# The forget gate's cumulative sum of a hybrid GLA and retention decoder, from a VectorE scan to TensorE matmuls

**Profiler page.** How to read it: one execution, slowest core, us unless ns; L and a number is a source line. 1 busy time by engine, 2 the same in 40 slices (tenths; PEclk the granted TensorE clock), 3 DMA queues, 4 the chain that set the end, 5 groups by cost and what they waited for, 6 DMA issues and landing times.

```text
span 1795.6 us, 26696 instructions
## 1 busy us (share of the span) xinstructions
PE 1752.0 (98%) x10250; PEld 1416.0 (79%) x10250; DVE 918.1 (51%) x2319; ACT 721.6 (40%) x1403; POOL 846.9 (47%) x657
## 2 busy tenths in 40 slices
PE   4999999999999999999999999999999999999996
PEld 3777888878788887888877778777887888878885
DVE  4644435665364453554544535557555555564454
ACT  3523245342453344442452424534245343453333
POOL 2435344464354544454434543546435564464543
PEclk8999999999999999999999999999999999999998
DMA  4322246533342244422443224364243422352232
GB/s 136 129 63 81 83 145 206 144 106 107 122 160 71 83 140 133 133 78 76 147 144 97 73 77 143 118 213 133 77 141 117 142 82 83 129 191 79 86 106 100
DMA packets 98463, 209.82 MB, mean 117 GB/s; under 512 B 12832, under 2 KB 15136, under 8 KB 98336
## 3 DMA queue, kind: packets, MB, share of 16 engines
q10 hardware_dynamic: 73728, 134.25, 23.2%
q1 hardware_dynamic: 24608, 73.87, 12.9%
HBM read 186.19 MB, written 21.89 MB: 116 GB/s over the span
## 4 chain that ended last, share of the span: by engine, by line
PE 91%; ACT 2%; POOL 2%; DMA 2%; issue 2%; DVE 1%; SPq 0%; ACTq 0%; POOLq 0%
PE bank L592 74%; PE bank L760 3%; PE bank L764 2%; PE bank L775 2%; PE bank L739 2%; POOL w_lo L255 2%; PE bank L325 2%; PE bank L601 2%; PE bank L798 2%; DMA w_stage<-in_w_slots 1%; PE bank L555 1%; PE bank L722 1%; PE bank L814 1%; PE bank L612 1%; ACT w_hi L248 0%
## 5 line engine op out<-in xcount | busy, mean ns | idle before, releaser
L255 POOL TENSOR_TENSOR w_lo<-w_stage,w_hi 128x512 fp32r<-128x512 f32 x252 | 345.9, 1389 | 403.3 <-ACT w_hi L248 403.3
L255 POOL TENSOR_TENSOR w_lo<-ss,w_hi 128x512 fp32r<-128x512 f32 x208 | 275.5, 1335 | 326.0 <-ACT w_hi L248 326.0
L592 PE MATMUL bank<-h_hi,w_hi 128*128 128x512 f32 x1024 | 416.3, 407 | 4.6 <-ACT region L928 4.6
L592 PE MATMUL bank<-h_lo,w_hi 128*128 128x512 f32 x1024 | 401.9, 393 | 0.0
L592 PE MATMUL bank<-h_hi,w_lo 128*128 128x512 f32 x1024 | 401.6, 392 | 0.0
L248 ACT ACTIVATE w_hi<-w_stage 128x512 fp32r<-128x512 f32 x252 | 149.1, 625 | 463.3 <-PE bank L592 294.2
L592 PEld LDWEIGHTS bank<-h_hi,w_hi 128*128 128x128 f32 x1024 | 193.3, 189 | 60.1 <-issue 17.6
L592 PEld LDWEIGHTS bank<-h_hi,w_lo 128*128 128x128 f32 x1024 | 193.2, 189 | 42.4
L592 PEld LDWEIGHTS bank<-h_lo,w_hi 128*128 128x128 f32 x1024 | 193.6, 189 | 39.0 <-issue 1.9
L592 PE MATMUL bank<-w_hi,m_hi 128*128 128x512 f32 x512 | 204.7, 400 | 0.0
L592 PE MATMUL bank<-w_hi,h_hi 128*128 128x512 f32 x512 | 203.1, 397 | 1.6 <-DVE region L1392 1.6
(11 more groups left out here) (187 smaller groups left out, 2386.1 us busy)
## 6 DMA issues: line engine op xcount, KB each, us to landing
w_stage<-in_w_slots ACTq DMA_DIRECT2D x252, 256.0 KB, 2.8
ss<-in_w_slots ACTq DMA_DIRECT2D x208, 256.0 KB, 2.9
v_b<-in_w_slots ACTq DMA_DIRECT2D x52, 256.0 KB, 2.9
xn<-in_x_prompt SPq DMA_DIRECT2D x20, 512.0 KB, 4.2
region<-in_x_prompt SPq DMA_DIRECT2D x16, 512.0 KB, 3.8
out_acts<-region SPq DMA_DIRECT2D x16, 512.0 KB, 3.5
xn<-out_acts SPq DMA_DIRECT2D x16, 512.0 KB, 5.0
region<-out_acts SPq DMA_DIRECT2D x16, 512.0 KB, 3.5
```

The lines of the kernel that those rows point to most:

```text
L255: pool.tensor_tensor(w_lo[:, r, c], stage(h), w_hi[:, r, c].bitcast(f32), ALU.subtract).then_inc(lo_done, 1)
L592: i = pe.matmul(P[q][:, :], x, y, start=(s == 0 and kk == 0 and c == 0), stop=(s == 3 and kk == 1 and c == 2), skip_group_check=True)
```

**Timings so far.**

| what | before |
|---|---|
| time, median of 3 | 1794.76 us (1793.92 to 1797.36) |
| the profiled execution's own time | 1797.36 us |
| its span in the profile | 1795.6 us |
| PE (TensorE matmul) busy | 1752.0 us, 98% |
| PEld (weight load, beside PE) busy | 1416.0 us, 79% |
| DVE (VectorE) busy | 918.1 us, 51% |
| ACT (ScalarE) busy | 721.6 us, 40% |
| POOL (GpSimd) busy | 846.9 us, 47% |
| chain that ended last | PE 91%, ACT 2%, POOL 2%, DMA 2%, issue 2%, DVE 1% |
| granted TensorE clock, mean | 0.992 |

**Reference program.**

```python
la = (jax.nn.log_sigmoid(glr @ gla_w2 + gla_b) / GLA_GATE_TAU).reshape(B, T, GLA_HEADS, GLA_DK)

def step(s, xs):                      # one chunk of the prompt
    qc, kc, vc, lc = xs
    b = jnp.cumsum(lc, axis=2)
    qd = qc * jnp.exp(b)
    kd = kc * jnp.exp(-b)
    att = jnp.where(mask, jnp.einsum('bhtk,bhsk->bhts', qd, kd), 0.0)
    o = jnp.einsum('bhts,bhsv->bhtv', att, vc) + jnp.einsum('bhtk,bhkv->bhtv', qd, s)
    b_last = b[:, :, -1:, :]
    s_new = (jnp.exp(b_last[:, :, 0, :])[..., None] * s
             + jnp.einsum('bhsk,bhsv->bhkv', kc * jnp.exp(b_last - b), vc))
    return s_new, o
```

**Patch.** The gate's product is computed with tokens on the partitions (`la` becomes `[token, tile, 256 features]`). The scan, and the two small scalings behind it on VectorE, are replaced by a matmul of each tile and half of the features with a constant 128x128 matrix `cum`, which sums up to each token, subtracts the sum up to the middle of the chunk and divides by TAU; the column of the middle holds that sum itself. The results go to ATT and OB. ScalarE takes the exponentials from there, 512 columns at once with no bias, and writes ones over the middle columns. Key transposes and scores now wait until ScalarE has read these banks. The state's update is issued tile by tile into the first half of ST, where it had been issued for two tiles at once into both halves.

```diff
-        la = sb("la", [128, 2, BLK])
+        la = sb("la", [128, TPB, 256])
-        keep = sb("keep", [128, BLK])
-        nb = sb("nb", [128, 2, 2, TPB])
+        cum = sb("cum", [128, 128])
...
@@ sync
                 sp.wait_ge(st_ps.sem, st_ps.at(n, 8))
-                sp.wait_ge(o_ps.sem, o_ps.at(n, 8))
...
@@ tensor: keys_natural and scores
-                            pe.wait_ge(la_sb.sem, la_sb.at(n, 1))
+                            pe.wait_ge(em_sb.sem, em_sb.at(n, 1))
...
-                            pe.wait_ge(la_sb.sem, la_sb.at(n, 2))
+                            pe.wait_ge(em_sb.sem, em_sb.at(n, 2))
...
@@ tensor: state_update
-                        pe.wait_ge(v_sb.sem, v_sb.at(n, 4 * g + t + 1))
                         for p in range(2):
                             for hh in range(2):
-                                h, r, c = 2 * p + hh, slice(64 * hh, 64 * hh + 64), 256 * (t % 2) + 128 * p
-                                i = pe.matmul(ST[r, c:c + 128], k_n[:, t, 64 * h:64 * h + 64], v_n[:, t, 128 * h:128 * h + 128], start=True, stop=True)
+                                h, r = 2 * p + hh, slice(64 * hh, 64 * hh + 64)
+                                i = pe.matmul(ST[r, 128 * p:128 * p + 128], k_n[:, t, 64 * h:64 * h + 64], v_n[:, t, 128 * h:128 * h + 128], start=True, stop=True)
...
@@ tensor: after slot 1, after slot 4
-                                pe.matmul(dst[:, :], w2b[:, 128 * hf:128 * hf + 128], lr_t[:, :], start=True, stop=True).then_inc(gate_x.sem, 1)
+                                for t2 in range(2):
+                                    t = 2 * hf + t2
+                                    i = pe.matmul(dst[:, 256 * t2:256 * t2 + 256], lr_t[:, TOK * t:TOK * t + TOK], w2b[:, :], start=True, stop=True)
+                                i.then_inc(gate_x.sem, 1)
+                        if w == 4:
+                            for p, dst in ((0, ATT), (1, OB)):
+                                pe.wait_ge(la_sb.sem, la_sb.at(n, 2))
+                                for t in range(TPB):
+                                    i = pe.matmul(dst[:, TOK * t:TOK * t + TOK], la[:, t, 128 * p:128 * p + 128], cum[:, :], start=True, stop=True)
+                                i.then_inc(cum_b.sem, 1)
...
-                            if t in (1, 3):
+                            if 1 <= t <= TPB:
                                 state_update(g, t - 1)
-                                state_update(g, t)
...
@@ scalar
-                        if w in (5, 6):
-                            p = 6 - w
-                            act.wait_ge(nb_sb.sem, nb_sb.at(n, p + 1))
-                            if p == 0 and n > NBLK * (DEPTH - 1):
-                                act.wait_ge(yw_sb.sem, yw_sb.at((n - 1) % NBLK, 4))
-                            for sgn in range(2):
-                                for t in range(TPB):
-                                    c = slice(TOK * t, TOK * t + TOK)
-                                    i = nc.scalar.activation(ex[:, p, sgn, c], la[:, p, c], ACT.Exp, scale=(1.0 - 2.0 * sgn) / TAU, bias=nb[:, p, sgn, t:t + 1])
-                            i.then_inc(ex_sb.sem, 1)
-                            nc.scalar.activation(em[:, :, p, 0], la[:, p, MID:BLK:TOK], ACT.Exp, scale=1.0 / TAU).then_inc(em_sb.sem, 1)
+                        if w == 6:
+                            for p, src in ((0, ATT), (1, OB)):
+                                act.wait_ge(cum_b.sem, cum_b.at(n, p + 1))
+                                if p == 0 and n > NBLK * (DEPTH - 1):
+                                    act.wait_ge(yw_sb.sem, yw_sb.at((n - 1) % NBLK, 4))
+                                for sgn in range(2):
+                                    nc.scalar.activation(ex[:, p, sgn, :], src[:, :], ACT.Exp, scale=1.0 - 2.0 * sgn).then_inc(ex_sb.sem, 1)
+                                nc.scalar.activation(em[:, :, p, 0], src[:, MID:BLK:TOK], ACT.Exp).then_inc(em_sb.sem, 1)
+                            for p in range(2):
+
+                                act.wait_ge(ex_sb.sem, ex_sb.at(n, 2 * p + 2))
+                                nc.scalar.activation(ex[:, p, :, MID:BLK:TOK], half[:, 0:2 * TPB].rearrange("p (a b) -> p a b", a=2), ACT.Exp, scale=0.0).then_inc(ex_one.sem, 1)
...
@@ vector: state
-                        vec.wait_ge(st_ps.sem, st_ps.at(n, 4 * g + t // 2 * 2 + 2))
-                        if t % 2 == 1:
-                            vec.wait_ge(o_ps.sem, o_ps.at(n, 4 * g + t + 1))
-                        st = ST[:, 256 * (t % 2):256 * (t % 2) + 256]
+                        vec.wait_ge(st_ps.sem, st_ps.at(n, 4 * g + t + 1))
...
@@ vector: w in (3, 4)
-                            vec.scalar_tensor_tensor(la[:, hf, :], (ATT, OB)[hf][:, :], 0.0, tmp[:, hf, :], ALU.min, ALU.subtract).then_inc(la_sb.sem, 1)
-                            vec.wait_ge(la_sb.sem, la_sb.at(n, hf + 1))
-                            vec.tensor_tensor_scan(la[:, hf, :], keep[:, :], la[:, hf, :], 0.0, ALU.mult, ALU.add).then_inc(scan_sb.sem, 1)
-                            vec.wait_ge(scan_sb.sem, scan_sb.at(n, hf + 1))
-                            for sgn in range(2):
-                                i = vec.tensor_scalar(nb[:, hf, sgn, :], la[:, hf, MID:BLK:TOK], (2.0 * sgn - 1.0) / TAU, None, ALU.mult)
-                            i.then_inc(nb_sb.sem, 1)
+                            vec.scalar_tensor_tensor(la[:, 2 * hf:2 * hf + 2, :].rearrange("p a n -> p (a n)"), (ATT, OB)[hf][:, :], 0.0, tmp[:, hf, :],
+                                                     ALU.min, ALU.subtract).then_inc(la_sb.sem, 1)
...
@@ constants
-    keep = np.broadcast_to((np.arange(BLK) % TOK != 0).astype(np.float32), (128, BLK))
+    cum = (((s_ <= t_).astype(np.float32) - (s_ <= MID)) / TAU).astype(np.float32)
+    cum[:, MID] = ((s_ <= MID) / TAU)[:, 0]
```

More of the change, by code:

```diff
@@ L171, in build @@
         proj = Count(sem("proj"), 24)
-        gate_x = Count(sem("gate_x"), 2)
+        gate_x, cum_b = Count(sem("gate_x"), 2), Count(sem("cum_b"), 2)
         kn_ps, kn_sb = Count(sem("kn_ps"), 4), Count(sem("kn_sb"), 4)
@@ L175, in build @@
         ht_ps = Count(sem("ht_ps"), 8)
-        lr_sb, gate_l, ex_sb, em_sb = Count(sem("lr_sb"), 1), Count(sem("gate_l"), 6), Count(sem("ex_sb"), 2), Count(sem("em_sb"), 2)
-        scan_sb, nb_sb = Count(sem("scan_sb"), 2), Count(sem("nb_sb"), 2)
+        lr_sb, gate_l, ex_sb, em_sb, ex_one = Count(sem("lr_sb"), 1), Count(sem("gate_l"), 6), Count(sem("ex_sb"), 4), Count(sem("em_sb"), 2), Count(sem("ex_one"), 2)
         k_raw, v_sb, g_tanh, o_sb = Count(sem("k_raw"), 2), Count(sem("v_sb"), 8), Count(sem("g_tanh"), 8), Count(sem("o_sb"), 8)
@@ L387, in _ @@
             load_nw(0)
-            for dst, name in ((ident, "ident"), (xs, "x_sample"), (keep, "keep"), (rmask, "rmask"), (kdec, "kdec"), (qdec, "qdec"),
+            for dst, name in ((ident, "ident"), (xs, "x_sample"), (cum, "cum"), (rmask, "rmask"), (kdec, "kdec"), (qdec, "qdec"),
                               (small, "small"), (gsum, "gsum"), (fin4, "fin4"), (bias_row, "bias_row")):
@@ L1255, in state @@
                                 c = slice(128 * p, 128 * p + 128)
-                                i = vec.scalar_tensor_tensor(s_ret[:, c], s_ret[:, c], small[:, 6 + p:7 + p], st[:, c], ALU.mult, ALU.add)
+                                i = vec.scalar_tensor_tensor(s_ret[:, c], s_ret[:, c], small[:, 6 + p:7 + p], ST[:, c], ALU.mult, ALU.add)
                             i.then_inc(sret_sb.sem, 1)
@@ L1259, in state @@
                         vec.wait_ge(sgla_sb.sem, sgla_sb.at(n, 1 + 2 * t))
-                        vec.tensor_tensor(s_gla[:, :], st, s_mid[:, :], ALU.add).then_inc(sgla_sb.sem, 1)
+                        vec.tensor_tensor(s_gla[:, :], ST[:, 0:256], s_mid[:, :], ALU.add).then_inc(sgla_sb.sem, 1)
                         vec.wait_ge(sgla_sb.sem, sgla_sb.at(n, 2 + 2 * t))
@@ L1376, in body @@
                         if w == 8:
-                            vec.wait_ge(ex_sb.sem, ex_sb.at(n, 2))
+                            vec.wait_ge(ex_one.sem, ex_one.at(n, 2))
                             vec.wait_ge(em_sb.sem, em_sb.at(n, 2))
@@ L1544 @@
         state_gla=state_in(f["state_gla"], np.arange(64)), state_ret=state_in(f["state_ret"], perm),
-        w_slots=slots, par=par, nw_all=nw_all, w2b=w2b, wg=wg, bias_row=bias_row, rope=rope, small=small, keep=keep, rmask=rmask, kdec=kdec, qdec=qdec,
+        w_slots=slots, par=par, nw_all=nw_all, w2b=w2b, wg=wg, bias_row=bias_row, rope=rope, small=small, cum=cum, rmask=rmask, kdec=kdec, qdec=qdec,
         ident=np.eye(128, dtype=np.float32), gsum=gsum, fin4=by_group(np.broadcast_to(f["final_norm_w"], (DECB, D))),
```

**Forecast.** The prediction took TensorE to bound the kernel where the change acts. It added 14.2 us for the cumulative sum and 0.5 us for weight changes to 1794.8 us, giving 1809.5 us, range 1806 to 1813.5 us.

**Effect.** The edit cost 0.61% of the run time.

| what | before | after |
|---|---|---|
| time, median of 4 | 1794.34 us (1792.85 to 1797.36) | 1805.62 us (1805.28 to 1806.18) |
| ratio after / before | | 1.0061, 95% interval 1.0043 to 1.0079 |
| span of the profiled execution | 1795.6 us | 1806.6 us |
| granted TensorE clock, mean | 0.992 | 0.995 |

A forecast was written before the change was run, and what follows sets the result against it.

The forecast's parts named there:

- That TensorE sets the time: Whole kernel: TensorE is busy 98% of the span, so work taken off VectorE and ScalarE gives back almost nothing.
- The price of the cumulative sum, 14.2 us: Cumulative sum on TensorE: eight 128-column float32 matmuls a block, 64 in all at 0.22 us each, add 14.2 us.
- The 0.5 us for the gate's extra weights: Gate: four 256-column matmuls stream as many columns as two of 512; extra weight changes add an estimated 0.5 us in all.
- That nothing waits for the sum's input or for the exponentials: After slot 4, `la` is ready before TensorE needs it; the exponentials should fit before key transposes after slot 7.
- That splitting the state's update adds none: State's update on TensorE: splitting it moves work and adds none.
- That the added work is paid for in full: TensorE's total: 14.2 and 0.5 us added whole to 1794.8 us, giving 1809.5 us; chance of slower 0.93.
- the wait of TensorE for ScalarE, 4.6 us: Projections, all eight blocks: 4.6 us, removed only in the faster case (1789.5 us, chance of faster 0.04) by relieved ScalarE and VectorE.

**Why the prediction was right in its direction and wrong in its size.**

The change puts new matmuls on TensorE, which has no room, and takes work off VectorE and ScalarE, which had plenty. The measured time is 1805.62 us after 1794.34 us, 11.3 us more; the prediction said 14.7 us more (1809.5 us, with 1806 to 1813.5 us as its range). The main cause of the slowdown is TensorE's added work, 18.0 us in eight blocks, less 6.5 us won back in two blocks, nearly all of it from a wait that TensorE already had and from slow matmuls behind that wait. Matmuls of the same kind and number as the added ones, put into the kernel before with nothing else of the change but the split of the state's update, made it 1807.94 us. The prediction failed in two steps: it put the split of the state's update at nothing, and it let all added work lengthen the time.

**That TensorE sets the time: right.** It is 98% busy before and after. VectorE lost 48 us of busy time and ScalarE 20 us, and that moved the time little, as the prediction said: a kernel with the old VectorE and ScalarE work and only TensorE's additions was 0.8 us longer than the changed one from the second of the eight blocks of 512 tokens to the last, and 2.3 us longer by the medians.

**The price of the cumulative sum, 14.2 us: right within 0.4 us. The 0.5 us for the gate's extra weights: not needed.** Eight 128-column float32 matmuls, added alone to the kernel before, lengthened an undisturbed block (the third, fourth, seventh and eighth, which hold no wait of the kind below) by 1.83 us, 14.6 us in all. The gate's matmuls took 1.73 us a block after 1.72, so the halved columns cost nothing.

**That nothing waits for the sum's input or for the exponentials: right.** In the second block the second half of `la` was written at 284.90 us and used at 292.20 us, and TensorE's list of waits after the change has no entry for `la` or for the exponentials.

**That splitting the state's update adds none: wrong, by 3.4 us.** The matmuls are the same, but they come in eight batches a block instead of four. Two tiles together took 1.02 us in the chain that ended last, one alone 0.59 us. Put alone into the kernel before, the split lengthened undisturbed blocks by 0.42 to 0.43 us and the time from 1794.79 to 1798.38 us (ratio 1.0016, interval 1.0007 to 1.0025). Four more batches for 0.43 us make 0.11 us for each. What in a batch costs that, the switch to matmuls on 64 of the array's 128 columns and back or the one half of ST that all batches now share, the runs do not separate. The prediction counted matmuls and left out batches.

**That the added work is paid for in full: wrong, by 6.5 us, and this decided the miss.** The prediction added up the new matmuls with no term for work that falls into time already lost. It saw the wait of TensorE for ScalarE, 4.6 us, but priced it as a thing that only lighter work elsewhere could remove, and at its own length. Two things were overlooked.

First, the wait stands in a place that the added work reaches. In the sixth block a burst of transfers keeps the DMA engines fully busy (share 1.00 to 1.04), weights land in 6.8 us where 2.8 us is usual, ScalarE waits for them and copies the values out of PSUM late, and TensorE waits 4.18 us for the bank. The new matmuls come earlier in that block. They bring TensorE to the wait 1.8 us later, and so do a part of their work in time that was lost before. The copies did not move back with TensorE: counted from the start of the block they began at 52.5 us before, and at 51.7 us with the eight matmuls added and ScalarE and VectorE untouched. In that kernel the wait shrank to 1.6 us and the sixth block from 226.73 to 223.33 us: 5.2 of the 6.0 us that the whole change wins back there. The 0.8 us by which the copies came earlier is no more than the scatter seen: with the split of the state's update alone, which changes nothing ahead of that place in the block, they began at 53.5 us. In the changed kernel they began at 50.9 us; whether the lighter work of ScalarE and VectorE brought them forward is not shown. That the burst makes the wait was shown by moving the 2 MB of the next input out of it, which took the kernel before from 1795.41 to 1790.02 us.

The Trainium skill's page "DMA: Bandwidth & Descriptors", section "Issuing engines are not separate DMA queues", says that transfers of all issuing engines run on the same 16 DMA engines and interleave. The trace agrees: with loads that SyncE issued in flight, the weights that ScalarE issued took 6.8 us to land instead of 2.8, and 3.2 us once the next input's load was moved away.

Second, the wait cost more than it showed. After 4.18 us without a matmul the granted clock was 0.50, and twelve matmuls started 0.43 us apart instead of 0.23: 2.5 us that no list of waits holds. With the split of the state's update alone, a wait of 5.25 us at the same place was again followed by a clock of 0.50, which cost about 1.4 us. With waits of 1.6, 1.5 and 0.76 us there, no matmul behind the wait ran at half pace. So the shorter wait gave back 3.4 us of standing still and 2.5 us of slow matmuls, together 5.9 of the 6.0 us. The page "TensorE: Matmul & The Clock Gate" of the Trainium skill, in "Part 1: The HAM clock gate", has the clock at 1.2 GHz after idle time and at 2.4 GHz when busy; the trace agrees, with 0.50 and 1.00 as the granted shares.

**The sum, mended:** 14.6 for the cumulative sum, plus 3.4 for the split update, less 6.0 in the sixth block and 0.5 in the second (where a wait of 0.4 us of the same kind went), is 11.5 us; 11.3 us were measured by the medians, 11.1 us between the two traced executions. The two errors of the prediction, 3.4 us too little and 6.5 us too much, had opposite signs, so that its number came so near was luck.

**What stays open.** How much there was to win back differs between executions of the kernel before. Of the 27 that were timed beside the other kernels, the eight with a mean granted clock of 0.996 or 0.997 took 1792.65 to 1794.13 us, and the ten with 0.991 or 0.992 took 1796.24 to 1798.28 us. The traced one is of the second kind (1797.36 us, 0.992): its clock is 0.50 for about 10 us in the first block, about 7 us in the sixth and nearly 12 us at the end. A mean of 0.996 has room for little more than the last of these. So part of the executions seems to lose little of the 2.5 us in the sixth block, but only one execution of the kernel before was traced, and this is not shown. The changed kernel's five executions took 1805.28 to 1808.45 us; the longest is the traced one. What splits the times of the changed kernel with the state's update in pairs again into two groups (1801.5 and 1804.7 us) is not known either; their clocks do not tell them apart.

**What to carry to other kernels.**

Price work added to the bounding engine block by block, not as count times cost alone: where a block holds a wait on another queue behind the new work, and what is waited for does not move back with it, the new work fills that wait first. Before pricing such a wait, look at the granted clock behind it: here a wait of 4.18 us had 2.5 us of slow matmuls behind it. And count batches as well as matmuls when small work is moved between streams of large matmuls: here each further batch cost 0.11 us.

**What was not expected of the hardware.**

A standstill of 4.18 us was followed by about 5 us at a granted clock of 0.50, which cost another 2.5 us; one of 1.6 us at the same place was followed by full clock. The cost of the low clock did not grow with the wait: behind 5.25 us, in the kernel with the split of the state's update alone, it was about 1.4 us. The state update's matmuls, on 64 of the array's 128 columns, cost TensorE 0.59 us for one tile and 1.02 us for two in a row, of which 0.11 us a batch remained after what the projections behind them took back.
